# Feed-forward block of layer 1: gate and up projections on x times g, with the factor per token applied later

## Chip, cores and metric

One Trainium2 chip, 8 cores, the same program on each. Each core holds 128 of the 1,024 prompt tokens plus the 128 tokens ahead of them that it needs, and 32 running-stream tokens; nothing passes between the cores. The metric is the device time in microseconds of the slowest core.

## What is computed

Two layers over a model width of 1,024. Layer 0 is a convolution module, layer 1 is attention; each is followed by a feed-forward block of inner width 2,816. The change touches only the feed-forward block of layer 1, with the RMS norm ahead of it:

```python
def rms_norm(x, g):
    y = xf * lax.rsqrt(jnp.mean(xf * xf, axis=-1, keepdims=True) + RMS_EPS)
    return (y * g.astype(jnp.float32)).astype(x.dtype)

def swiglu_ffn(h, w_gate, w_up, w_down):
    return (jax.nn.silu(h @ w_gate) * (h @ w_up)) @ w_down

xp = xp + mp                    # mp: attention through its output projection
xp = xp + swiglu_ffn(rms_norm(xp, g_ffn[i]), w_gate[i], w_up[i], w_down[i])
```

Write r for the factor rsqrt(mean(x*x) + eps) of a token. Then h = x*g*r, and since r is one number per token, h @ w = r * ((x*g) @ w).

## The kernel before

**Layout.** Features lie on the 128 partitions, tokens along the free dimension: x is 8 blocks (KD = 8) of 128 features by the tokens. In layer 1's feed-forward block a core works on NQ = 160 tokens (128 of its own, 32 of the running stream). The constant `rs` holds r for every token, the same on all partitions.

**Products in two parts.** Every float32 operand is split: a high part (`whi`, `xh`, `hid` part 0) that TensorE takes directly, and the rest (`wlo`, `xl`, `hid` part 1). `pair` (L382) is one step over a block of 128 features: one matmul of `whi` with high and low part of x side by side (128x320, written "whi 128x320" in the rows) and one of `wlo` with the high part alone (128x160). The two halves of the PSUM bank are added by VectorE when it reads them (`sum2`, L1022, a reduction over two columns; `add_own`, L1041, adds one half after the other).

**Weights.** There are 176 weight tiles of 128x1024 (`TAGS`, L68). Each goes through three steps: a DMA of 512 KB from SyncE into one of 5 `raw` buffers (L630); a copy by ScalarE into `whi` (`hi`, L659 to 665); a subtraction by VectorE into `wlo` (`low`, L878 to 882). Both run AHEAD = 5 tiles ahead of TensorE. `hi(n)` waits until the DMA has landed and until TensorE is done with tile n-5, whose buffer it overwrites; `low(n)` waits for `hi(n)`; the DMA of tile n+5 waits for `low(n)`.

**PSUM ring.** Four banks in turn: `take` (L326) makes TensorE wait until the tile four places earlier in the ring has been read ("freed").

**Order of the work around the change.** All engines run in the order in which their code is written, each waiting on counters that the others raise.

1. TensorE does the 8 tiles of the output projection of attention, `("wo", d)` (L617). VectorE adds each to x (`add_own`, L1154 to 1157) and between them does `low` of a weight tile. ScalarE does `hi` and the squares of x, two blocks at a time (L858 to 866). GpSimd adds up the squares (L1192 to 1202).
2. TensorE runs 14 `spin` matmuls (L619; they compute nothing that is used), `mean(3)` (four products with a matrix of 1/1024, L408 to 419), and 9 more spins. ScalarE makes r from the mean: Ln, then Exp (`factors`, L681 to 687).
3. VectorE makes `xn` = x*g*r (L1166), ScalarE copies it to `xh` (L870), VectorE subtracts to `xl` (L1163): 8 blocks of each. TensorE starts the first three tiles G0, U0, G1 side by side as the blocks come (`proj2_fresh`, L397).
4. The 22 feed-forward tiles (`ffn`, L746 and L997). For each, gate tile G and up tile U: VectorE sums G into `t1`, does `low` of the tile 5 after G, sums U into `t2`, multiplies silu(t1) by t2 into `af`, does `low` of the tile 5 after U, and subtracts the high part of `af` from it (`hid` part 1). ScalarE does `hi` of the tile 5 after G, silu of `t1`, `hi` of the tile 5 after U, and the copy of `af` to `hid` part 0.
5. The down projection (L436 to 460): 8 output blocks d, each 22 steps over the `hid` tiles, so the first of them (d = 0) needs all 22 tiles, in order. VectorE adds each to x (L1173), SyncE writes y out (L651).

Of the kernel before, what the change touches and what calls it, by code (L numbers as in the profile page):

```python
# [60 lines left out]
BLOCKS = D // P  # L61

# [65 lines left out]
def build(nc):  # L128
# [18 lines left out]
    with ExitStack() as ctx:  # L147
# [17 lines left out]
        with ExitStack() as c:  # L165
            xn = sb("xn", [P, KD, NQ], F32, c)
# [88 lines left out]
        x_part, y_part, q_sum, xn_ready = (sem(n) for n in ("x_part", "y_part", "q_sum", "xn_ready"))  # L255
# [69 lines left out]
        def _(pe):  # L325
# [71 lines left out]
            def proj2_fresh(tags, src, ready, n0):  # L397

                b = [take(t) for t in tags]
                pe.wait_ge(w_lo, N_AT[tags[-1]] + 1)  # L400
                for k in range(KD):
                    pe.wait_ge(ready, n0 + k + 1)
                    for j in range(len(tags)):
                        ins = pair(b[j], tags[j], src, k, 0)
                        if k == KD - 1:
                            ins.then_inc(t_full, 1)

            def mean(e):  # L408

                b = take(("mean", e))  # L410
                w = N_OF[e]
                pe.wait_ge(ss_ready, sums_done(e))
                for z in range(2):
                    ins = nc.tensor.matmul(ps[:, b, 0:w], ones_d[:], ssum[:, z, 0:w], start=(z == 0), stop=(z == 1 and e not in STRAIGHT))  # L414
                if e in STRAIGHT:
                    pe.wait_ge(sq_ready, 4 * (e + 1))
                    for z in range(2):
                        ins = nc.tensor.matmul(ps[:, b, 0:w], ones_d[:], sq[:, 3, z, 0:w], start=False, stop=(z == 1))
                ins.then_inc(t_full, 1)
# [6 lines left out]
            def ffn(l):  # L426
                first = [(w, l, ft) for ft in range(FT) for w in "GU"]
                if l == 0:
                    norm(1, first[0], 0, NT)
                    for t in first[1:]:  # L430
                        proj(t, 0, NT, xh, xl)
                else:
                    proj2_fresh(first[:3], xhl, xl_ready, 3 * KD)
                    for t in first[3:]:
                        proj2(t, xhl)
# [183 lines left out]
            spin(14)  # L619
            mean(3)  # L620
            spin(9)
# [3 lines left out]
        def _(sp):  # L625
# [25 lines left out]
            for d in range(KD):  # L651
                freed(sp, ("out", 1, d))
                sp.dma_start(y_d[:, d, :], x_of(3, d)).then_inc(out_done, 16)
# [4 lines left out]
        def _(act):  # L658
# [87 lines left out]
            def ffn(l, n):  # L746
                nc.scalar.preload_act_table_set("silu_and_others")
                for ft in range(FT):
# [9 lines left out]
                    freed(act, ("G", l, ft))  # L758
# [99 lines left out]
            for d in range(KD):  # L858
                if d < KD - 1:
                    hi(N_AT["wo", d] + AHEAD)  # L860
                j = (d if d == KD - 1 else d - 1) // 2
                if d % 2 == 0 and d or d == KD - 1:
                    freed(act, ("wo", 2 * j + 1))
                    if j == 0:
                        act.wait_ge(ss_ready, sums_done(2))
                    nc.scalar.activation(sq[:, j, :, 0:NQ], x_pair(3, j), ACT.Square).then_inc(sq_ready, 1)
            factors(3)
            for k in range(KD):
                act.wait_ge(xn_ready, k + 1)
                nc.scalar.activation(xh[:, k, 0:NQ], xn[:, k, :], ACT.Copy).then_inc(xh_ready, 1)  # L870
            hi(N_AT["wo", KD - 1] + AHEAD)
# [5 lines left out]
        def _(dve):  # L877
# [119 lines left out]
            def ffn(l, n):  # L997
                for ft in range(FT):
# [7 lines left out]
                    low(N_AT[g] + AHEAD)  # L1006
                    if l == 0:
                        times_rs(t2[ft % 2][:, 0:n], u, n)
                    else:
                        sum2(t2[ft % 2][:, 0:n], u)  # L1010
# [20 lines left out]
            def to_layer1(d):  # L1031

                key = ("out", 0, d)
                full(dve, key)
                a = ps[:, bank(key), 0:NT]
                nc.vector.tensor_tensor(x1[:, d, WIN:SEG], x0[:, d, PAD + S0:PAD + S0 + TS], a[:, S0:S0 + TS], ALU.add)
                nc.vector.tensor_tensor(x1[:, d, :].rearrange("p (s n) -> p s n", s=2)[:, :, 0:P],
                                        x0[:, d, PAD:NE].rearrange("p (s n) -> p s n", s=2),
                                        a.rearrange("p (s n) -> p s n", s=2), ALU.add).then_inc(free(key), 1)

# [113 lines left out]
            for d in range(KD):  # L1154
                add_own(("wo", d), d, x_part)
                if d < KD - 1:
                    low(N_AT["wo", d] + AHEAD)
            dve.wait_ge(rs_ready, 4)


            def xn_low(k):
                dve.wait_ge(xh_ready, 3 * KD + k + 1)
                nc.vector.tensor_tensor(xl[:, k, 0:NQ], xn[:, k, :], f(xh[:, k, 0:NQ]), ALU.subtract).then_inc(xl_ready, 1)  # L1163

            for k in range(KD):
                nc.vector.scalar_tensor_tensor(xn[:, k, :], x_of(3, k), col(C_G["ffn1"] + k), rs[:, 0:NQ], ALU.mult, ALU.mult  # L1166
                                               ).then_inc(xn_ready, 1)
                if k:
                    xn_low(k - 1)
            xn_low(KD - 1)  # L1170
            low(N_AT["wo", KD - 1] + AHEAD)
            ffn(1, NQ)
            for m in range(FT):  # L1173
                for d in ends_in(m):
                    add_own(("out", 1, d), d, y_part)
# [171 lines left out]
```

## Time and profile before

| | us |
|---|---|
| device time of the runs shown | 554.52, 556.48, 624.1; median 556.48 |
| the profiled execution | 554.13 |
| its span on the slowest core (core 2), first to last instruction | 552.2 |
| spans of all cores | 543.8 to 552.2 |
| TensorE matmul busy, of the span | 532.1 (96%) |
| VectorE busy | 408.8 (74%) |
| ScalarE busy | 312.0 (56%) |

The profiled execution's 554.13 us is its own device time; the span is what lies between the first and the last instruction on the slowest core, so 1.9 us lie around it. PE is TensorE's matmuls, PEld its weight loads, DVE is VectorE, ACT is ScalarE, POOL is GpSimd. L12 is line 12 of the kernel; helpers such as `pair` show the line of the instruction that they issue (L334 for every product of weights). All rows below are of core 2.

### The profile page before, as it was taken

Reading aid. Unit: us, or ns where it says so; the run is one execution under the profiler, and the core shown is the slowest. Engines: PE = TensorE matmul, PEld = TensorE weight load, DVE = VectorE, ACT = ScalarE, POOL = GpSimd, SP = SyncE. Lnnn points to the kernel's source line nnn. Section 1 sums busy time; section 2 is a strip of 40 time slices with the busy share of each in tenths; the row PEclk is TensorE's granted clock in tenths of the full one; section 3 lists DMA queues with packets and bytes.
Section 4 is the critical chain, followed back from the end, with each engine's and each line's share of the span. In section 5 each row is a group of like instructions: output and inputs, shape, how many; then the busy total and the mean of one; then the engine's idle time right before and its main releaser. Section 6 shows DMA issues by size and latency. Waiting matters only on the chain.

```text
span 552.2 us, 10990 instructions; the slowest of 8 cores (543.8 to 552.2 us)
## 1 busy us (share of the span) xinstructions
PE 532.1 (96%) x4446; PEld 509.8 (92%) x4446; DVE 408.8 (74%) x729; ACT 312.0 (56%) x520; POOL 48.5 (9%) x80
## 2 busy tenths in 40 slices
PE   6989999798999999999999999978999999999998
PEld 6968887698999999999999999967999999999997
DVE  4677878669776777777555557996878999998662
ACT  6654545685644445445344457886447666666450
POOL 3132534203000000000001110000010000000000
PEclk8889999999999999999999999998999999999999
DMA  8945543306876656666665586300864888878870
GB/s 224 335 157 165 169 163 116 96 13 216 238 238 192 184 177 190 187 192 188 188 183 177 183 292 198 100 1 1 251 207 158 271 287 255 251 261 244 259 220 18
DMA packets 29889, 102.74 MB, mean 186 GB/s; under 512 B 3440, under 2 KB 5488, under 8 KB 29696
## 3 DMA queue, kind: packets, MB, share of 16 engines
q1 hardware_dynamic: 28512, 98.77, 57.5%
q10 hardware_dynamic: 1328, 3.29, 1.9%
q8 instruction: 35, 0.57, 0.4%
q14 instruction: 14, 0.11, 0.1%
HBM read 100.81 MB, written 1.46 MB: 185 GB/s over the span
## 4 chain that ended last, share of the span: by engine, by line
PE 89%; DVE 6%; ACT 2%; DMA 1%; issue 1%; SPq 0%; DVEq 0%; ACTq 0%
PE ps L334 78%; PE ps L477 5%; PE ps L465 2%; DMA x<-x_d 1%; DVE wlo L882 1%; DVE xs L913 1%; DVE sco L1121 1%; PE ps L414 1%; DVE ptl L1136 1%; PE ps L551 1%; PE ps L597 0%; ACT xhl L673 0%; ACT pth L840 0%; DVE sco L1131 0%; PE ps L577 0%
## 5 line engine op out<-in xcount | busy, mean ns | idle before, releaser
L882 DVE TENSOR_TENSOR wlo<-raw,whi 128x1024 fp32r<-128x1024 f32 x176 | 216.8, 1235 | 78.5 <-ACT whi L665 77.9
L665 ACT ACTIVATE whi<-raw 128x1024 fp32r<-128x1024 f32 x176 | 185.1, 1055 | 133.8 <-PE ps L334 126.0
L334 PE MATMUL ps<-xhl,whi 128*128 128x256 f32 (+3 forms) x1440 | 250.9, 307 | 3.6 <-ACT xhl L673 2.3
L334 PEld LDWEIGHTS ps<-xhl,whi 128*128 128x128 f32 x1440 | 209.7, 190 | 8.6 <-ACT xhl L673 3.8
L334 PE MATMUL ps<-xhl,wlo 128*128 128x160 f32 (+3 forms) x928 | 173.5, 266 | 0.0
L334 PEld LDWEIGHTS ps<-xhl,wlo 128*128 128x128 f32 x928 | 147.5, 192 | 0.0
L334 PE MATMUL ps<-hid,whi 128*128 128x256 f32 (+1 forms) x528 | 108.1, 303 | 0.0
L334 PE MATMUL ps<-hid,wlo 128*128 128x256 f32 (+1 forms) x352 | 91.7, 260 | 0.0
L334 PEld LDWEIGHTS ps<-hid,whi 128*128 128x128 f32 x528 | 87.1, 189 | 0.0
L334 PEld LDWEIGHTS ps<-hid,wlo 128*128 128x128 f32 x352 | 66.8, 190 | 0.0
L477 PE MATMUL ps<-xs,dw 128*32 128x256 f32 (+1 forms) x512 | 31.0, 396 | 3.6 <-DVE xs L913 3.6
L477 PEld LDWEIGHTS ps<-xs,dw 128*32 128x32 f32 (+1 forms) x512 | 17.2, 114 | 15.2 <-issue 6.7
L1202 POOL TENSOR_TENSOR ssum<-sq 128x572 f32<-128x572 f32 (+3 forms) x4 | 5.3, 1330 | 264.4 <-ACT sq L778 156.5
L913 DVE COPY xs<-gx 32x284 f32<-32x284 f32 x64 | 26.9, 420 | 1.9
L892 DVE TENSOR_TENSOR t<-ps,rs 128x256 f32<-128x256 f32 x44 | 18.7, 424 | 11.2 <-PE ps L334 9.0
L465 PE MATMUL ps<-ident 128*128 128x128 f32 x130 | 18.9, 308 | 4.8 <-DVE mn L1121 2.5
L465 PEld LDWEIGHTS ps<-ident 128*128 128x128 f32 x130 | 17.8, 220 | 5.4 <-DVE mn L1121 3.0
L1026 DVE TENSOR_REDUCE t<-ps 128x160 f32<-128x320 f32 x44 | 21.3, 484 | 0.6 <-PE ps L334 0.6
L713 ACT ACTIVATE xs<-gx 32x284 f32<-32x284 f32 (+1 forms) x40 | 17.5, 437 | 6.0 <-DVE gx L947 5.2
L765 ACT ACTIVATE hid<-af 128x256 fp32r<-128x256 f32 (+1 forms) x44 | 16.3, 370 | 7.6 <-DVE af L1013 7.1
L1013 DVE TENSOR_TENSOR af<-sl,t 128x256 f32<-128x256 f32 (+1 forms) x44 | 16.5, 376 | 5.3 <-DVE t L892 0.5
L759 ACT ACTIVATE sl<-t 128x256 f32<-128x256 f32 (+1 forms) x44 | 16.0, 364 | 5.8 <-DVE t L1026 3.8
(158 smaller groups left out, 496.2 us busy)
## 6 DMA issues: line engine op xcount, KB each, us to landing
raw<-w_d SPq DMA_DIRECT2D x176, 512.0 KB, 4.6
dw<-dw_d SPq DMA_DIRECT2D x8, 512.0 KB, 5.1
bias<-bias_d ACTq DMA_DIRECT2D x1, 2048.0 KB, 10.1
x<-x_d SPq DMA_DIRECT2D x4, 286.0 KB, 7.3
y_d<-x SPq DMA_DIRECT2D x8, 80.0 KB, 3.7
sbias<-sbias_d ACTq DMA_DIRECT2D x1, 320.0 KB, 6.7
conv_d<-st SPq DMA_DIRECT2D x1, 240.0 KB, 2.2
small<-small_d SPq DMA_DIRECT2D x1, 209.0 KB, 10.1
```

The source lines that it names most:

```text
L334: return nc.tensor.matmul(o, w[:, wc], src, start=start, stop=stop)
L465: nc.tensor.matmul(ps[:, 4, 0:P], ident[:], ident[:], start=True, stop=True)
L477: ins = nc.tensor.matmul(ps[Q * g:Q * (g + 1), b, 0:NT], dw[c % 2][r, g, u, :], xs[c % 2][r, g, SHIFTS * u:SHIFTS * u + NT], start=(u == 0 ...
L665: nc.scalar.activation(whi[wslot(n)][:], raw[n % RAW][:], ACT.Copy).then_inc(w_hi, 1)
L713: nc.scalar.activation(dst, src, ACT.Copy).then_inc(xs_act, 1)
L759: nc.scalar.activation(sl[ft % 2][:, 0:n], t1[ft % 2][:, 0:n], ACT.Silu).then_inc(sl_ready, 1)
L765: nc.scalar.activation(hid[l][:, ft, 0, :], af[ft % 2][:, 0:n], ACT.Copy).then_inc(ah_ready, 1)
L882: nc.vector.tensor_tensor(wlo[wslot(n)][:], raw[n % RAW][:], f(whi[wslot(n)][:]), ALU.subtract).then_inc(w_lo, 1)
L892: nc.vector.tensor_tensor(dst, ps[:, bank(key), 0:n], rs[:, c0:c0 + n], ALU.mult).then_inc(free(key), 1)
L913: nc.vector.tensor_copy(dst, src).then_inc(xs_dve, 1)
L1013: nc.vector.tensor_tensor(af[ft % 2][:, 0:n], sl[ft % 2][:, 0:n], t2[ft % 2][:, 0:n], ALU.mult).then_inc(a_ready, 1)
L1026: nc.vector.tensor_reduce(dst, both, mybir.AxisListType.X, ALU.add).then_inc(free(key), 1)
```

## The change

- The normalised `xn` is gone. During the output projection ScalarE makes `xh` = x*g of each block as soon as it has been added up, and VectorE makes `xl` from the same x (`x_low`, a multiply and subtract in one instruction). Neither needs r.
- TensorE goes from the output projection straight into G0, U0 and G1. G1 lags by two steps, since its PSUM bank comes free last; `mean(3)` stands inside, after step 4. Both spins are left out.
- r is applied in two places: to the gate sum `t1` ahead of silu (a new multiply on VectorE in every one of the 22 tiles, behind the `low` that follows the gate sum), and to the output of the down projection (`add_scaled`: sum of the halves, times r, plus x). The up part is left without its r there: the down projection is linear, so that factor of silu(r*G) * (r*U) can be multiplied in behind it.
- ScalarE's silu waits for that multiply (`g_ready`) and no longer for the gate sum.

```diff
-            def proj2_fresh(tags, src, ready, n0):
+            def proj2_fresh(tags, src, ready, n0, at, between):
+                b = {}
+                for step in range(KD + LAG):
+                    if step < KD:
+                        pe.wait_ge(ready, n0 + step + 1)
+                    for j, t in enumerate(tags):
+                        k = step - (LAG if j == len(tags) - 1 else 0)
+                        if not 0 <= k < KD:
+                            continue
+                        if k == 0:
+                            b[j] = take(t)
+                            pe.wait_ge(w_lo, N_AT[t] + 1)
+                        ins = pair(b[j], t, src, k, 0)
...
+                    if step == at:
+                        between()
...
-                    proj2_fresh(first[:3], xhl, xl_ready, 3 * KD)
+                    b = take(("mean", 3))
+                    proj2_fresh(first[:3], xhl, xl_ready, 3 * KD, 4, lambda: mean(3, b))
...
-            spin(14)
-            mean(3)
-            spin(9)
             ffn(1)
...
             for d in range(KD):
-                freed(sp, ("out", 1, d))
+                sp.wait_ge(y_ready, d + 1)
...
-                    freed(act, ("G", l, ft))
+                    if l == 0:
+                        freed(act, ("G", l, ft))
+                    else:
+                        act.wait_ge(g_ready, ft + 1)
                     nc.scalar.activation(sl[ft % 2][:, 0:n], t1[ft % 2][:, 0:n], ACT.Silu).then_inc(sl_ready, 1)
                     hi(h + 1 + AHEAD)
...
-                if d < KD - 1:
+                if d < KD - 2:
                     hi(N_AT["wo", d] + AHEAD)
...
+                freed(act, ("wo", d))
+                nc.scalar.activation(xh[:, d, 0:NQ], x_of(3, d), ACT.Copy, scale=col(C_G["ffn1"] + d)).then_inc(xh_ready, 1)
...
+            for d in (KD - 2, KD - 1):
+                hi(N_AT["wo", d] + AHEAD)
             factors(3)
...
                     low(N_AT[g] + AHEAD)
+                    if l == 1:
+                        if ft == 0:
+                            dve.wait_ge(rs_ready, 4)
+                        freed(dve, g)
+                        nc.vector.tensor_tensor(t1[ft % 2][:, 0:n], t1[ft % 2][:, 0:n], rs[:, 0:n], ALU.mult).then_inc(g_ready, 1)
...
+            def add_scaled(key, d):
+                sum2(t1[d % 2][:, 0:NQ], key)
+                freed(dve, key)
+                nc.vector.tensor_tensor(t2[d % 2][:, 0:NQ], t1[d % 2][:, 0:NQ], rs[:, 0:NQ], ALU.mult).then_inc(y_part, 1)
+                dve.wait_ge(y_part, d + 1)
+                nc.vector.tensor_tensor(x_of(3, d), x_of(3, d), t2[d % 2][:, 0:NQ], ALU.add).then_inc(y_ready, 1)
...
             for d in range(KD):
                 add_own(("wo", d), d, x_part)
-                if d < KD - 1:
+                if d:
+                    x_low(3, d - 1)
+                if d < KD - 2:
                     low(N_AT["wo", d] + AHEAD)
-            dve.wait_ge(rs_ready, 4)
...
+            x_low(3, KD - 1)
+            for d in (KD - 2, KD - 1):
+                low(N_AT["wo", d] + AHEAD)
             ffn(1, NQ)
             for m in range(FT):
                 for d in ends_in(m):
-                    add_own(("out", 1, d), d, y_part)
+                    add_scaled(("out", 1, d), d)
```

The order of the instructions at the places that the prediction speaks of. First TensorE behind the output projection, before the change: `whi4` and `wlo4` are its last tile, `whi0` is G0, `whi1` is U0.

```order
L334 MATMUL ps<-ohl,whi4 128x320
L334 MATMUL ps<-ohl,wlo4 128x160
L465 MATMUL ps<-ident 128x128 x14
L414 MATMUL ps<-ssum,ones_d 128x160 [waits ss_ready,t_free1]
L414 MATMUL ps<-ssum,ones_d 128x160
L418 MATMUL ps<-sq,ones_d 128x160 [waits sq_ready]
L418 MATMUL ps<-sq,ones_d 128x160
L465 MATMUL ps<-ident 128x128 x9
L334 MATMUL ps<-xhl,whi0 128x320 [waits w_lo,t_free0,xl_ready,t_free3,t_free2]
```

The same place now. `t_free1`, `t_free2` and `t_free3` are the banks of the output projection's tiles 4, 5 and 6.

```order
L334 MATMUL ps<-ohl,whi4 128x320
L334 MATMUL ps<-ohl,wlo4 128x160
L334 MATMUL ps<-xhl,whi0 128x320 [waits t_free2,w_lo,xl_ready,t_free1]
L334 MATMUL ps<-xhl,wlo0 128x160
L334 MATMUL ps<-xhl,whi1 128x320 [waits w_lo,t_free3]
L334 MATMUL ps<-xhl,wlo1 128x160
L334 MATMUL ps<-xhl,whi0 128x320 [waits xl_ready]
```

G0 now starts directly behind the projection and needs only the first block of x; U0 waits for the bank of the last tile but one.

Next VectorE in the first feed-forward tile, before the change.

```order
L1026 TENSOR_REDUCE t1_0<-ps 128x160 [waits t_full]
L882 TENSOR_TENSOR wlo0<-raw0,whi0 128x1024 [waits w_hi]
L1026 TENSOR_REDUCE t2_0<-ps 128x160 [waits t_full]
L1013 TENSOR_TENSOR af_0<-sl_0,t2_0 128x160 [waits t_free3,sl_ready]
L882 TENSOR_TENSOR wlo1<-raw1,whi1 128x1024 [waits w_hi]
L1017 TENSOR_TENSOR hid1<-af_0,hid1 128x160 [waits ah_ready]
```

And now.

```order
L1039 TENSOR_REDUCE t1_0<-ps 128x160 [waits t_full]
L889 TENSOR_TENSOR wlo0<-raw0,whi0 128x1024 [waits w_hi]
L1019 TENSOR_TENSOR t1_0<-t1_0,rs 128x160 [waits t_free2,rs_ready]
L1039 TENSOR_REDUCE t2_0<-ps 128x160 [waits t_full]
L1026 TENSOR_TENSOR af_0<-sl_0,t2_0 128x160 [waits t_free3,sl_ready]
L889 TENSOR_TENSOR wlo1<-raw1,whi1 128x1024 [waits w_hi]
L1030 TENSOR_TENSOR hid1<-af_0,hid1 128x160 [waits ah_ready]
```

The multiply by `rs` stands behind the 128x1024 subtraction, between the two sums.

Last ScalarE in the same tile, now; before, the order is the same, and silu waits for `t_free2`, the gate sum, where it now waits for `g_ready`.

```order
L671 ACTIVATE whi0<-raw0 128x1024 [waits t_full,w_in0]
L768 ACTIVATE sl_0<-t1_0 128x160 [waits g_ready]
L671 ACTIVATE whi1<-raw1 128x1024 [waits t_full,w_in1]
L774 ACTIVATE hid1<-af_0 128x160 [waits a_ready]
```

Silu, and with it the weight copy that stands behind it, can start only when VectorE has done `low` and the multiply.

## Rows read from the trace of the kernel before

**Rows 1.** Chain that ended last, in order of time, its end: start us, us

```profile
405.73 3.16 PE ps L465 x28
...
412.08 137.48 PE ps L334 x1056
```

**Rows 2.** Windows, core 2: stretch, its us, PE, PEld, DVE, ACT, POOL busy, clock, DMA

```profile
460.00:502.00 42.00, 42.00 (x326) 42.00 (x325) 38.55 (x62) 27.05 (x41) 0.00 (x0) 1.00 0.82 252
```

**Rows 3.** Timeline of VectorE, one feed-forward tile, start us, us

```profile
422.52 0.48 DVE L1026 TENSOR_REDUCE t<-ps 128x160 f32<-128x320 f32 x1
422.92 1.21 DVE L882 TENSOR_TENSOR wlo<-raw,whi 128x1024 fp32r<-128x1024 f32 x1
424.06 0.48 DVE L1026 TENSOR_REDUCE t<-ps 128x160 f32<-128x320 f32 x1
424.64 0.33 DVE L1013 TENSOR_TENSOR af<-sl,t 128x160 f32<-128x160 f32 x1
424.88 1.22 DVE L882 TENSOR_TENSOR wlo<-raw,whi 128x1024 fp32r<-128x1024 f32 x1
426.02 0.32 DVE L1017 TENSOR_TENSOR hid<-af,hid 128x160 fp32r<-128x160 f32 x1
426.26 0.48 DVE L1026 TENSOR_REDUCE t<-ps 128x160 f32<-128x320 f32 x1
```

**Rows 4.** Timeline of ScalarE, from the mean to the second feed-forward tile

```profile
410.02 0.39 ACT L684 ACTIVATE rs<-ps,eps 128x160 f32<-128x160 f32 x1 [1.71 <-PE ps L418]
...
416.22 1.28 ACT L747 ACT_TABLE_LOAD   x1
418.08 1.06 ACT L665 ACTIVATE whi<-raw 128x1024 fp32r<-128x1024 f32 x1 [0.58 <-PE ps L334]
...
423.04 0.34 ACT L759 ACTIVATE sl<-t 128x160 f32<-128x160 f32 x1 [0.48 <-DVE t L1026]
423.28 1.04 ACT L665 ACTIVATE whi<-raw 128x1024 fp32r<-128x1024 f32 x1
```

**Rows 5.** Timeline of VectorE, output projection to the end of the gate products

```profile
398.26 1.23 DVE L882 TENSOR_TENSOR wlo<-raw,whi 128x1024 fp32r<-128x1024 f32 x1 [0.74 <-ACT whi L665]
...
401.71 1.49 DVE L882 TENSOR_TENSOR wlo<-raw,whi 128x1024 fp32r<-128x1024 f32 x1
...
405.43 1.80 DVE L882 TENSOR_TENSOR wlo<-raw,whi 128x1024 fp32r<-128x1024 f32 x1
...
410.81 0.68 DVE L1166 SCALAR_TENSOR_TENSOR xn<-x,small,rs 128x160 f32<-128x160 f32 x2 [3.01 <-ACT rs L687]
...
418.03 0.49 DVE L1026 TENSOR_REDUCE t<-ps 128x160 f32<-128x320 f32 x1 [0.56 <-PE ps L334]
419.18 1.23 DVE L882 TENSOR_TENSOR wlo<-raw,whi 128x1024 fp32r<-128x1024 f32 x1 [0.66 <-ACT whi L665]
...
506.12 0.32 DVE L1017 TENSOR_TENSOR hid<-af,hid 128x160 fp32r<-128x160 f32 x1
```

**Rows 6.** Timeline of GpSimd, second sum of squares

```profile
405.27 0.87 POOL L1202 TENSOR_TENSOR ssum<-ssum,sq 128x320 f32<-128x320 f32 x1 [3.15 <-ACT sq L866]
```

**Rows 7.** Timeline of TensorE, the mean

```profile
408.73 0.71 PE L414 MATMUL ps<-ssum,ones_d 128*128 128x160 f32 x4
409.28 0.71 PE L418 MATMUL ps<-sq,ones_d 128*128 128x160 f32 x4
409.82 2.17 PE L465 MATMUL ps<-ident 128*128 128x128 f32 x18
```

**Rows 8.** Windows as in group 2, around stretches in which TensorE waited

```profile
12.00:16.00 4.00, 3.98 (x16) 3.85 (x17) 3.57 (x4) 2.80 (x4) 1.26 (x1) 0.50 1.00 325
107.40:111.00 3.60, 1.97 (x18) 2.00 (x17) 2.76 (x8) 3.56 (x9) 0.00 (x0) 1.00 0.02 5
369.20:371.20 2.00, 0.02 (x2) 0.01 (x1) 1.94 (x10) 0.67 (x3) 0.00 (x0) 1.00 0.00 0
372.40:375.60 3.20, 3.20 (x18) 2.83 (x17) 1.97 (x8) 0.85 (x4) 0.00 (x0) 0.50 0.00 0
```

More of the change, by code:

```diff
@@ L61 @@
 BLOCKS = D // P
+LAG = 2
 def ffn_order(l):
@@ L164, in build @@
             ql = sb("ql", [P, KD, OWN], F32R, c)
-        with ExitStack() as c:
-            xn = sb("xn", [P, KD, NQ], F32, c)
         sb("x0_room", [P, KD * NE])
@@ L254, in build @@
             "xh_ready", "xl_ready", "sq_ready", "ss_ready", "rs_ready"))
-        x_part, y_part, q_sum, xn_ready = (sem(n) for n in ("x_part", "y_part", "q_sum", "xn_ready"))
+        x_part, y_part, q_sum, y_ready = (sem(n) for n in ("x_part", "y_part", "q_sum", "y_ready"))
+        g_ready = sem("g_ready")
         xs_dve, xs_act, xs_pool, dw_in = sem("xs_dve"), sem("xs_act"), sem("xs_pool"), [sem(f"dw_in{i}") for i in range(2)]
@@ L395, in proj2, with mean @@
                 ins.then_inc(t_full, 1)
-            def proj2_fresh(tags, src, ready, n0):
[L399 to L404, printed above, removed]
+            def proj2_fresh(tags, src, ready, n0, at, between):
[11 more added lines that the diff above has]
+                        ins = pair(b[j], t, src, k, 0)
                         if k == KD - 1:
                             ins.then_inc(t_full, 1)
-            def mean(e):
-                b = take(("mean", e))
+                    if step == at:
+                        between()
+            def mean(e, b=None):
+                b = take(("mean", e)) if b is None else b
                 w = N_OF[e]
@@ L858, in _ @@
             for d in range(KD):
-                if d < KD - 1:
+                if d < KD - 2:
                     hi(N_AT["wo", d] + AHEAD)
[L861 to L864, printed above, removed]
+                freed(act, ("wo", d))
+                nc.scalar.activation(xh[:, d, 0:NQ], x_of(3, d), ACT.Copy, scale=col(C_G["ffn1"] + d)).then_inc(xh_ready, 1)
+                if d % 2 == 1:
+                    if d == 1:
                         act.wait_ge(ss_ready, sums_done(2))
-                    nc.scalar.activation(sq[:, j, :, 0:NQ], x_pair(3, j), ACT.Square).then_inc(sq_ready, 1)
+                    nc.scalar.activation(sq[:, d // 2, :, 0:NQ], x_pair(3, d // 2), ACT.Square).then_inc(sq_ready, 1)
+            for d in (KD - 2, KD - 1):
+                hi(N_AT["wo", d] + AHEAD)
             factors(3)
[L868 to L871, printed above, removed]
             ffn(1, NQ)
@@ L1155, in _ @@
                 add_own(("wo", d), d, x_part)
-                if d < KD - 1:
+                if d:
+                    x_low(3, d - 1)
+                if d < KD - 2:
                     low(N_AT["wo", d] + AHEAD)
-            dve.wait_ge(rs_ready, 4)
[L1161 to L1171, printed above, removed]
+            x_low(3, KD - 1)
+            for d in (KD - 2, KD - 1):
+                low(N_AT["wo", d] + AHEAD)
             ffn(1, NQ)
```

## Prediction

> **What bounds the kernel now.** I read the chain that ended last first, from its end. Its last piece is one unbroken run of 1,056 products of TensorE from 412.08 us, 137.48 us long [rows 1]: gate, up and down projection of the last feed-forward block, nothing waited for. That is 528 pairs (whi, wlo) of 0.2604 us; a projection of 8 pairs takes 2.08 us, a feed-forward tile (gate and up) 4.17 us. Ahead of it stand the spins from 405.73 us: the last product of the output projection ended there, so 6.35 us pass without useful products, but for the mean, which takes 1.09 us (from its first product to the spins behind it) [rows 1, 7]. This gap is what the change can win, at most about 5.3 us.
>
> Then I looked at who is close behind TensorE. In a window in the middle of the gate and up products TensorE is busy 42.00 of 42 us, VectorE 38.55, ScalarE 27.05 [rows 2]. VectorE has 8% to spare, or 0.34 us in a tile of 4.17 us. So a multiply for each tile must be looked at not as a sum but as a chain: who waits for whom within a tile [rows 3, 4].
>
> **Part 1: the early start.** Costs of x_low first: the same form (multiply by a column, 128x160) takes 0.38 us and two take 0.68, so one more delays VectorE by 0.30 [rows 5]. During the output projection VectorE does eight of them. Five stand ahead of the addition of tile 6, which before is done when the low at 405.43 begins; 1.5 us, of which about 0.6 falls into the 0.74 us that VectorE waited for whi at 398.26 [rows 5]. GpSimd's two sums of squares also hold up a low: the one beside the sum at 405.27 took 1.80 instead of 1.22, the one at 401.71 1.49 [rows 5, 6]. Before, only the first of these (0.27) lay ahead of tile 6's addition; now x is squared earlier, and I expect both there and each to hit nearly in full, about 0.55 each, 0.8 more. Its bank is free at about 405.5 + 0.9 + 0.8 = 407.2.
>
> The Trainium skill, "SBUF — State Buffer", section "SBUF: two separate sides", says that a VectorE operation with two SBUF inputs and a GpSimd operation exclude each other for the whole instruction. By that, the low at 405.43 would have lost the 0.71 us that GpSimd's sum still had to run; the row shows 0.58. With the page's value for both, the bank would be free 0.3 us later and the end as well.
>
> TensorE does one pair of G0 at 405.73 and waits until 407.2 for the bank of U0. Twelve pairs bring it through step 4 to 410.3, the mean to 411.4; G0's last pair is the seventh after that, 413.3, and G1's, the last of the three tiles, the eleventh, 414.3. Before, they ended at 412.08 + 24 x 0.26 = 418.3. So TensorE is 4.0 us ahead here; the rest of the 5.3 goes to the wait for the bank.
>
> **Part 2: the multiply in every tile.** On VectorE a short operation on 160 columns delays the next by 0.24 us (426.02 to 426.26). Its whole tile before, without waits, takes 3.74 us (422.52 to 426.26) [rows 3]. With the multiply it is 3.98, still under TensorE's 4.17: on VectorE alone the multiply would be hidden. But silu now waits for it, the multiply stands behind a low, and on ScalarE the weight copy of the up tile stands behind silu. The chain of one tile, with starts of rows:
> - gate sum to low: 0.40 (422.52 to 422.92) [rows 3]
> - low to multiply: 1.14 (as 422.92 to 424.06)
> - multiply until silu starts: 0.32 + 0.04 (duration as at 426.02; silu at 423.04 started 0.04 after the gate sum's end) [rows 3, 4]
> - silu to the weight copy: 0.24 (423.04 to 423.28)
> - weight copy to the low that needs it: 1.04 + 0.04 (the low at 419.18 followed the copy of 418.08 so) [rows 4, 5]
> - low to the subtraction of hid: 1.14; from there to the next gate sum: 0.24 [rows 3]
>
> Sum 4.60 us, and the next gate sum starts the same chain. Each link is an engine working in its written order, so no tile can be shorter, however early TensorE is. Before, silu needed only the gate sum: the copy of 423.28 was ready at 424.32, 0.56 before the low that wanted it (424.88), and the chain was VectorE's alone. So the block changes its bound, from TensorE at 4.17 to this chain at 4.60, 0.43 us per tile. TensorE may be three tiles ahead (four banks), and then waits for VectorE to free one.
>
> The multiply itself is not in the trace. The nearest rows are the subtraction of hid (0.32) and af (0.33), both two SBUF operands of the same size, so I take 0.32; bounds are 0.24 (the distance of two such) and 0.48 (the sum from PSUM). Over 20 tiles that is -1.6 to +3.2 us.
>
> Now the dates. ScalarE: mean at 411.4, Ln, Exp 0.8 (0.39 and one like it) and the table 1.28 [rows 4]: free at 413.6, when G0 is done. Its copy then starts the chain in the middle: 1.08 + 1.14 + 0.36 + 0.24 + 1.08 + 1.14 + 0.24 = 5.28 us later the second gate sum, at 418.9. Before it was at 422.5: still 3.6 us ahead. Twenty more tiles take 92.0 us: last gate sum at 510.9, last hid part 4.36 later, done at 515.6. Before, that hid part was done at 506.4 [rows 5].
>
> **Part 3: the wait moves into the down projection.** Its first output needs all 22 hid tiles. TensorE before reached the 22nd, pair 374, at 412.08 + 373 x 0.2604 = 509.2, 2.8 after it was ready. Now the pair starts at 515.6, so the 155 pairs from there on are late by 6.4 us. TensorE gets its bank for that output when the last gate sum but one is read, at 506.8, does 21 pairs until 512.3, and then stands 3.3 us.
>
> After a wait of 2.0 us at 369.2 the granted clock fell to 0.50, that is 1.2 instead of 2.4 GHz, from 372.4 to 375.6; in the stretch 107.4 to 111, in which TensorE stood 1.6 us, it stayed at 1.00 [rows 8]. So I count the clock as lost behind 3.3 us: 3.2 us at half speed, 1.6 us. Bounds: nothing, and 2.0 us (the four us at 0.50 from 12 on) [rows 8].
>
> **Part 4: the end.** The last output is summed, multiplied and added where before it was added twice: one step more, of 0.58 (424.06 to 424.64, sum to the operation that needs it) [rows 3], on the path. SyncE's outputs follow y_ready instead of the bank: nothing.
>
> **Costed at nothing:** the squares and xh on ScalarE beside the output projection, hidden because each waits for an addition of VectorE anyway and ScalarE then had gaps; the two weight copies and lows moved behind x_low (their tiles U1 and G2 are wanted only after 414.3, and they are done by about 412). The removed spins kept the clock up; without them TensorE waits some 1.2 us at 406, less than the 1.6 that did no harm.
>
> **Sum.** 6.4 + 1.6 + 0.6 = 8.6 us more: 554.13 + 8.6 = 562.7 by the profiled execution. That execution lies 0.4 below the lowest run and 2.35 below the median; I add 0.8 and forecast 563.5 us, or 1.3% over the median. A measurement of this kernel tells about 2%, or 11 us, from no change, so I expect a small loss that counts as the same.
>
> **Rivals.**
> 1. The chain doesn't bind and TensorE stays the bound. For it: VectorE alone fits, 3.98 against 4.17. Then the 4.0 us ahead stay, less 0.6 at the end: 554.13 - 3.4 = 550.7, or 551.5 by the runs. Against it: the order of the code, in which the copy cannot pass silu. Chance 0.08.
> 2. TensorE's clock swings in the gate and up products, since TensorE now waits 0.43 us in each tile for banks. At half the clock a tile takes 8.33 us instead of 4.17, so TensorE becomes the bound again when it spends more than a fifth of the time there; at half of the time a tile takes 4.17 / 0.75 = 5.56 us, 0.96 over the chain, 20 us in all: 584. It counts as slower (by 11 us) from about a quarter of the time on. For it: the fall after 369.2. Against it: the clock stayed at 1.00 through 107.4 to 111, where TensorE was busy 1.97 of 3.60 us, far less than the 9 parts in 10 here [rows 8]. Chance 0.10. The Trainium skill, "TensorE: Matmul & The Clock Gate", section "A second HAM failure mode: psum-queue depth-cycling", describes just this: micro-idles while cycling through PSUM banks made the clock swing between its two levels. The trace has no stretch of such short waits for banks that lost the clock.
> 3. The change doesn't do what it says: G0 to G1 start no earlier, because the blocks of x or the banks come later than I work out. Each us of it adds one to all that follows; with 3 us lost, 566.5. For it: VectorE runs 1.5 us behind TensorE there already. Chance 0.04.
>
> **How the numbers follow.** Forecast 0.78, rivals 0.08, 0.10 and 0.04. The forecast's own range is 558 to 567.5: the clock from 0 to 2.0 instead of 1.6, the multiply from -1.6 to +3.2, a us each way for part 1. The range 556 to 569 leaves out rival 1 and most of rival 2, with little of the forecast. Slower by over 2% (567.6 and more): 0.09 of rival 2, 0.03 of the forecast, 0.01 of rival 3. Faster by over 2% would need twice the whole gap: 0.01.
>
> **What would show it.** Right: gate sums of VectorE 4.6 us apart throughout, each up tile's low waiting some 0.6 us for ScalarE's copy, TensorE with idle time ahead of most tiles and a wait of 3 us once in the down projection with the clock at half behind it. Gate sums 4.17 apart and TensorE unbroken would show rival 1; 0.50 in the clock's windows between 415 and 507, rival 2; G0's first sum later than 415, rival 3. If the gate sums are at neither distance, a link of the chain is priced wrong.

## The result and the profile after

The changed kernel takes 564.57 us (median of 6 runs, 562.17 to 567.18), against 556.14 for the kernel before in runs beside it. The ratio is 1.0156 with a 95% interval of 1.0120 to 1.0192: a small loss, inside the 2% that count as the same. Some executions of either kernel, such as the one of 624.1 us in the table of the kernel before, are slower on some cores by several per cent and more, and the ratios leave them out. The profiled execution took 564.63 us; its slowest core is core 5 with a span of 562.8 us. Rows are of core 5 where nothing else is said; where a time is set against the kernel before, it is core 2 of both (spans 552.2 and 561.2 us).

The chain that ended last, its end (start us, us), answers to [rows 1]:

```profile
407.74 3.35 PE ps L334 x24
...
418.23 1.23 DVE wlo L889
422.81 1.23 DVE wlo L889
...
509.90 1.23 DVE wlo L889
515.99 43.59 PE ps L334 x310
```

The unbroken piece of 1,056 products is gone. Between 418 and 516 us the chain runs through VectorE's lows of the up tiles, one per tile, 4.58 us apart (the rows between are left out); TensorE is back on it only for the last 310 products (155 pairs). The waits between 414 and 520 us say who waits for whom (engine, line, releaser: us in total, times, longest):

```profile
ACT sl L768 <- DVE t L1019: 46.1, 22, 2.1
DVE wlo L889 <- ACT whi L671: 13.5, 24, 1.1
PEld ps L334 <- DVE t L1039: 6.8, 17, 0.4
PE ps L334 <- DVE t L1039: 3.5, 16, 0.2
...
PE ps L334 <- DVE hid L1030: 3.1, 1, 3.1
```

ScalarE's silu (L768) waits for the multiply (L1019) in all 22 tiles, VectorE's low then for ScalarE's copy, and TensorE for VectorE: for a bank in 16 or 17 tiles, and once, 3.1 us long, for the last hid part. One tile on VectorE answers to [rows 3]:

```profile
424.19 0.49 DVE L1039 TENSOR_REDUCE t<-ps 128x160 f32<-128x320 f32 x1
424.59 1.22 DVE L889 TENSOR_TENSOR wlo<-raw,whi 128x1024 fp32r<-128x1024 f32 x1
425.72 0.32 DVE L1019 TENSOR_TENSOR t<-t,rs 128x160 f32<-128x160 f32 x1
425.96 0.49 DVE L1039 TENSOR_REDUCE t<-ps 128x160 f32<-128x320 f32 x1
426.55 0.33 DVE L1026 TENSOR_TENSOR af<-sl,t 128x160 f32<-128x160 f32 x1
427.40 1.23 DVE L889 TENSOR_TENSOR wlo<-raw,whi 128x1024 fp32r<-128x1024 f32 x1 [0.52 <-ACT whi L671]
428.54 0.32 DVE L1030 TENSOR_TENSOR hid<-af,hid 128x160 fp32r<-128x160 f32 x1
428.78 0.48 DVE L1039 TENSOR_REDUCE t<-ps 128x160 f32<-128x320 f32 x1
```

ScalarE at the start of the block (the table of silu, then the first copy) and in the same tile answers to [rows 4]:

```profile
413.03 1.28 ACT L753 ACT_TABLE_LOAD   x1
414.32 1.06 ACT L671 ACTIVATE whi<-raw 128x1024 fp32r<-128x1024 f32 x1
...
426.08 0.34 ACT L768 ACTIVATE sl<-t 128x160 f32<-128x160 f32 x1 [2.12 <-DVE t L1019]
426.32 1.04 ACT L671 ACTIVATE whi<-raw 128x1024 fp32r<-128x1024 f32 x1
```

Read the two together: the multiply runs from 425.72 to 426.04, silu starts at 426.08, the copy of the up tile's weights stands behind silu and ends at 427.36, and the low that needs it starts at 427.40, 0.52 us after VectorE was free for it. The next gate sum begins 4.59 us after this one (424.19 to 428.78).

The windows show the clock (stretch, its us, busy us of PE, PEld, DVE, ACT, POOL, granted clock, DMA's busy share and GB/s), as [rows 2, 8] do before:

```profile
418.00:506.00 88.00, 84.63 (x628) 81.59 (x627) 75.88 (x134) 47.70 (x79) 0.00 (x0) 1.00 0.77 228
...
516.00:522.00 6.00, 6.00 (x25) 6.00 (x26) 4.55 (x6) 3.00 (x4) 0.00 (x0) 0.50 0.63 182
522.00:523.00 1.00, 1.00 (x7) 1.00 (x7) 0.00 (x0) 0.99 (x1) 0.00 (x0) 0.66 0.98 401
523.00:560.00 37.00, 36.56 (x282) 36.37 (x280) 23.52 (x33) 13.78 (x13) 0.00 (x0) 1.00 0.57 169
```

Through the tiles the clock stays at full speed although TensorE stops for a bank in most of them. Behind the wait of 3.1 us it is at half, 1.2 GHz, for 6 us and part of a seventh. That long it is on core 5 alone; the next stretch holds the same place of core 2 and core 5:

```profile
500.00:526.00 26.00, 22.47 (x158) 21.89 (x157) 21.33 (x35) 15.76 (x21) 0.00 (x0) 0.93 0.79 241
...
500.00:526.00 26.00, 22.45 (x147) 21.89 (x146) 19.92 (x32) 14.66 (x20) 0.00 (x0) 0.87 0.80 237
```

A mean of 0.93 over 26 us is 1.8 us lost, and all cores but core 5 have 0.93; 0.87 is 3.4.

The start of the block, which prediction part 1 is about. VectorE's lows in the output projection, as [rows 5]:

```profile
399.78 1.23 DVE L889 TENSOR_TENSOR wlo<-raw,whi 128x1024 fp32r<-128x1024 f32 x1 [1.55 <-ACT whi L671]
401.81 1.22 DVE L889 TENSOR_TENSOR wlo<-raw,whi 128x1024 fp32r<-128x1024 f32 x1
...
405.88 1.22 DVE L889 TENSOR_TENSOR wlo<-raw,whi 128x1024 fp32r<-128x1024 f32 x1
```

ScalarE ahead of the first of these lows:

```profile
398.69 1.06 ACT L671 ACTIVATE whi<-raw 128x1024 fp32r<-128x1024 f32 x1 [1.95 <-DMA raw<-w_d]
```

GpSimd's two sums of squares beside them, as [rows 6]:

```profile
402.56 1.20 POOL L1214 TENSOR_TENSOR ssum<-sq 128x320 f32<-128x320 f32 x1 [78.24 <-ACT sq L875]
406.57 1.25 POOL L1214 TENSOR_TENSOR ssum<-ssum,sq 128x320 f32<-128x320 f32 x1 [2.81 <-ACT sq L875]
```

TensorE's first product of U0, which follows the first pair of G0:

```profile
407.74 0.42 PE L334 MATMUL ps<-xhl,whi 128*128 128x320 f32 x1 [1.36 <-DVE x L1068]
```

The lows kept their 1.22 us; it is GpSimd's sums that got longer, from 0.88 and 0.87 to 1.20 and 1.25. The wait of 1.36 us for U0's bank is there, but it follows the 1.55 us that VectorE waited at 399.78 for a copy whose weights ScalarE got late from the DMA (the copy at 398.69, 1.95 us).

Where the time went, on core 2: the first gate sum came 4.2 us earlier than before (413.86 against 418.03), the second 3.1 us earlier (419.44 against 422.52), and the last hid part began 9.4 us later (515.54 against 506.12). The early start is there. From the second gate sum to the last hid part it is then 96.1 us where it was 83.6, and TensorE, which before came to that hid part 2.8 us after it was ready, now waits for it. Half a us of these dates is not the change's: the first product of the output projection, from which on the two kernels differ, starts at 389.62 on core 2 where it started at 389.10 (over all cores of the two profiles from 381.9 to 391.3). From that product to the end of the span core 2 needs 171.6 us where it needed 163.1, 8.5 us more; the span grew by 9.0.

### The profile page after: what moved, and what is told of

Its sections match the earlier page's. It is cut to its first block, busy times and chain, and to the rows that moved or that the text cites. A ratio compares the mean times of both kernels' runs of the same rounds, so it can differ in the third digit from the quotient of the medians.

```text
span 562.8 us, 10921 instructions; the slowest of 8 cores (553.6 to 562.8 us)
## 1 busy us (share of the span) xinstructions
PE 534.3 (95%) x4400; PEld 508.1 (90%) x4400; DVE 414.3 (74%) x751; ACT 307.8 (55%) x520; POOL 49.1 (9%) x80
## 4 chain that ended last, share of the span: by engine, by line
PE 66%; DVE 20%; ACT 7%; DMA 4%; issue 2%; SPq 1%; DVEq 0%; ACTq 0%
PE ps L334 57%; DVE wlo L889 11%; ACT whi L671 5%; PE ps L486 5%; DMA raw<-w_d 4%; DVE t L1039 2%; DVE xs L920 1%; DVE sco L1142 1%; DVE hid L1030 1%; DVE t L1019 1%; PE ps L474 1%; DVE ptl L1157 1%; PE ps L560 1%; PE ps L606 0%; PE ps L422 0%
## 5 line engine op out<-in xcount | busy, mean ns | idle before, releaser
L334 PE MATMUL ps<-hid,whi 128*128 128x256 f32 (+1 forms) x528 | 111.3, 309 | 3.3 <-DVE hid L1030 3.1
L334 PE MATMUL ps<-hid,wlo 128*128 128x256 f32 (+1 forms) x352 | 92.9, 264 | 0.0
L334 PEld LDWEIGHTS ps<-hid,whi 128*128 128x128 f32 x528 | 89.0, 193 | 3.7 <-DVE hid L1030 3.3
L334 PEld LDWEIGHTS ps<-hid,wlo 128*128 128x128 f32 x352 | 68.8, 195 | 0.0
L768 ACT ACTIVATE sl<-t 128x256 f32<-128x256 f32 (+1 forms) x44 | 16.2, 369 | 47.9 <-DVE t L1019 46.1
L1039 DVE TENSOR_REDUCE t<-ps 128x160 f32<-128x320 f32 x52 | 25.2, 485 | 7.9 <-PE ps L334 7.9
L894 DVE SCALAR_TENSOR_TENSOR xhl<-x,small,xhl 128x286 fp32r<-128x286 f32 (+3 forms) x32 | 19.7, 642 | 1.9 <-ACT xhl L679 1.1
L1232 POOL COPY xs<-gx 32x284 f32<-32x284 f32 (+1 forms) x24 | 16.4, 682 | 25.1 <-DVE gx L954 24.2
L474 PE MATMUL ps<-ident 128*128 128x128 f32 x84 | 13.4, 327 | 4.8 <-DVE mn L1142 2.5
```

The costliest lines, as they stand in the source:

```text
L334: return nc.tensor.matmul(o, w[:, wc], src, start=start, stop=stop)
L474: nc.tensor.matmul(ps[:, 4, 0:P], ident[:], ident[:], start=True, stop=True)
L894: nc.vector.scalar_tensor_tensor(xl[:, k, 0:n], x_of(e, k), col(C_G[NORMS[e]] + k), f(xh[:, k, 0:n]), ALU.mult, ALU.subtract).then_inc(xl_ ...
L1039: nc.vector.tensor_reduce(dst, both, mybir.AxisListType.X, ALU.add).then_inc(free(key), 1)
L1232: nc.gpsimd.tensor_copy(dst, src).then_inc(xs_pool, 1)
```

## The experiments

Ten runs. The theory: the multiply makes the tile a chain through VectorE and ScalarE (multiply, silu, copy, low), in written order, and the chain sets 4.58 us. The rivals: VectorE simply has too much work; TensorE's short waits cost clock; the early start is worth little. Ratios are to the kernel before, run beside each; rows are of the slowest core of each run.

**The multiply ahead of the low.** VectorE does the same work, but silu gets its operand a low earlier.

```diff
-                    low(N_AT[g] + AHEAD)
                     if l == 1:
...
                         nc.vector.tensor_tensor(t1[ft % 2][:, 0:n], t1[ft % 2][:, 0:n], rs[:, 0:n], ALU.mult).then_inc(g_ready, 1)
+                    low(N_AT[g] + AHEAD)
```

> Changed kernel with the multiply by r placed directly behind the gate sum, ahead of the low of the tile 5 after G. Chain theory: silu can start 0.95 us after the gate sum and the up tile's weight copy is ready before its low; VectorE alone then takes 0.59 + 0.24 + 1.14 + 0.59 + 0.24 + 1.14 + 0.24 = 4.18 us per tile, TensorE 4.17. Gate sums 4.17 to 4.2 us apart, no wait of 3 us in the down projection, no lost clock: 552 to 554.5 us. Rival (VectorE is simply too full, its work per tile is what binds): work per tile is the same or larger, gate sums stay 4.6 us apart and the time at 563 to 566.

Measured: ratio 0.9923 (0.9887 to 0.9960), a small gain. VectorE's tiles stand 4.10 us apart, and TensorE runs its last 1,030 products without a stop, 4.16 us a tile: it came to them earlier, and VectorE is still catching up. VectorE's timeline of one:

```profile
455.78 0.48 DVE L1039 TENSOR_REDUCE t<-ps 128x160 f32<-128x320 f32 x1
456.30 0.32 DVE L1018 TENSOR_TENSOR t<-t,rs 128x160 f32<-128x160 f32 x1
...
459.88 0.49 DVE L1039 TENSOR_REDUCE t<-ps 128x160 f32<-128x320 f32 x1
```

The multiply that needs the sum follows it after 0.52 us (a low that doesn't need it after 0.40), somewhat less than expected. With no operation more or less, the loss became a gain: the order costs it, not the amount of work.

**ScalarE's copy ahead of silu.** VectorE's order stays as in the changed kernel.

```diff
                     else:
+                        hi(h + 1 + AHEAD)
                         act.wait_ge(g_ready, ft + 1)
                     nc.scalar.activation(sl[ft % 2][:, 0:n], t1[ft % 2][:, 0:n], ACT.Silu).then_inc(sl_ready, 1)
-                    hi(h + 1 + AHEAD)
+                    if l == 0:
+                        hi(h + 1 + AHEAD)
```

> Changed kernel with the weight copy of the up tile ahead of silu on ScalarE; VectorE's program is untouched, the multiply still stands behind the low. Chain theory: VectorE alone takes 3.98 us per tile, TensorE binds at 4.17: 552.5 to 554.5 us, gate sums 4.17 us apart, VectorE no longer waiting 0.5 us in each tile for the up tile's copy. Rival (VectorE too full, or the multiply late for silu whatever ScalarE's order): 4.6 us apart, 563 to 566.

Measured: ratio 0.9917 (0.9886 to 0.9948). VectorE's timeline, one tile:

```profile
456.10 0.48 DVE L1041 TENSOR_REDUCE t<-ps 128x160 f32<-128x320 f32 x1
...
458.70 1.22 DVE L891 TENSOR_TENSOR wlo<-raw,whi 128x1024 fp32r<-128x1024 f32 x1
...
460.07 0.48 DVE L1041 TENSOR_REDUCE t<-ps 128x160 f32<-128x320 f32 x1
```

The low no longer waits, and the tile takes 3.97 us: VectorE's own work with the multiply, which the prediction put at 3.98. It keeps to that until it has caught up with TensorE; from 480 us on its tiles stand 4.16 us apart. The window shows TensorE unbroken (columns as above):

```profile
420.00:500.00 80.00, 80.00 (x617) 80.00 (x617) 76.97 (x141) 52.40 (x81) 0.00 (x0) 1.00 0.85 262
```

One link cut at either of two places, on either engine, and the 4.58 is gone. Both times lie under the expected ones by 1 to 4 us, in part because the early start is worth more than was expected (the next run).

**Without the multiply.** The gate then goes without its r; the output's r stays.

```diff
-                    if l == 0:
-                        freed(act, ("G", l, ft))
-                    else:
-                        act.wait_ge(g_ready, ft + 1)
+                    freed(act, ("G", l, ft))
...
-                        freed(dve, g)
-                        nc.vector.tensor_tensor(t1[ft % 2][:, 0:n], t1[ft % 2][:, 0:n], rs[:, 0:n], ALU.mult).then_inc(g_ready, 1)
```

> Changed kernel without the multiply ahead of silu: the gate is not scaled by r, silu waits for the gate sum as in the kernel before. What is left is the early start and the scaling of the output. Both theories: TensorE at 4.17 us per tile, 552 to 554 us, that is 2 to 4 us under the kernel before; the early start alone is worth that. If it is at 556 or above, the early start gains nothing and part 1 of the prediction is wrong.

Measured: ratio 0.9913 (0.9878 to 0.9947). That is what the early start with its longer tail is worth alone, 0.9% or 4.8 us of 556, somewhat more than the 2 to 4 expected. The two kernels above, which have the multiply, lie within 0.1% of it: where the chain is open, 22 multiplies cost nothing that shows.

**One more operation on VectorE, where it waits.** A maximum of the multiply's form, its result unused, between `af` and the up tile's low.

```diff
+                    if l == 1:
+                        nc.vector.tensor_tensor(qtmp[:, 0, :], sl[ft % 2][:, 0:n], sl[ft % 2][:, 0:n], ALU.max)
                     low(N_AT[u] + AHEAD)
```

> Changed kernel with one more VectorE operation of the multiply's size (128x160, result unused) in each of the 22 tiles, between af and the up tile's low, where VectorE waits 0.52 us for ScalarE's copy. Chain theory: it fits into that wait, gate sums stay 4.59 us apart, time 563.5 to 565.5 us. Rival (VectorE's work per tile binds): 0.24 us more per tile, gate sums 4.83 us apart, 569 to 571 us.

Measured: ratio 1.0111 (1.0050 to 1.0173), no more than the changed kernel's 1.0156 (1.0120 to 1.0192); the times, 559.56 to 562.66 us, lie under the expected ones, and the distance of the tiles is what decides. VectorE's timeline:

```profile
456.05 0.48 DVE L1041 TENSOR_REDUCE t<-ps 128x160 f32<-128x320 f32 x1
...
456.88 0.32 DVE L1029 TENSOR_TENSOR qtmp<-sl 128x160 f32<-128x160 f32 x1
457.49 1.23 DVE L889 TENSOR_TENSOR wlo<-raw,whi 128x1024 fp32r<-128x1024 f32 x1 [0.28 <-ACT whi L671]
```

The operation takes 0.24 us of the wait, 0.52 before and 0.28 now, and the gate sums stay 4.58 us apart. So VectorE's load is not what sets the tile.

**The chain alone, in the kernel before.** The early start is left out: before, with a maximum of `t1` with itself where the multiply is, and silu waiting for it.

```diff
-                    freed(act, ("G", l, ft))
+                    if l == 0:
+                        freed(act, ("G", l, ft))
+                    else:
+                        act.wait_ge(g_ready, ft + 1)
...
+                    if l == 1:
+                        freed(dve, g)
+                        nc.vector.tensor_tensor(t1[ft % 2][:, 0:n], t1[ft % 2][:, 0:n], t1[ft % 2][:, 0:n], ALU.max).then_inc(g_ready, 1)
```

> Kernel before, early start not made, with one VectorE operation (t1 = max(t1, t1), same size, same values) put where the changed kernel has its multiply, behind the low that follows the gate sum, and silu waiting for it. Chain theory: the chain alone makes the loss: 5.28 us from the first weight copy behind G0 to the second gate sum, then 20 tiles of 4.58, so the last hid part at 519.6 on the core of the trace instead of 506.4, the down projection's 22nd pair 10.4 us late, 1.7 to 3.3 us of lost clock: 566 to 570 us, 1.02 to 1.025 of the kernel before. Rival (the loss comes from the other edits, x_low and the squares inside the output projection or the scaling of the output): 555 to 557.

Measured: ratio 1.0223 (1.0183 to 1.0262), as expected: without the early start the loss is larger than the changed kernel's. Its waits between 414 and 520 us are those of the changed kernel:

```profile
ACT sl L763 <- DVE t L1013: 46.1, 22, 2.1
...
PE ps L335 <- DVE hid L1024: 3.1, 1, 3.1
```

**The same with the copy ahead of silu.** The edit on ScalarE is that of the second experiment.

> The same as e4_before_chain, and the up tile's weight copy ahead of silu on ScalarE. Chain theory: VectorE takes 3.98 us per tile, TensorE binds again, and the added operation costs nothing: 554 to 556.5 us, the kernel before within 0.4%. Rival (the operation's work on VectorE is what costs): as e4_before_chain.

Measured: ratio 0.9966 (0.9940 to 0.9992). The 2.2% are gone. The end of its chain that ended last is the piece of [rows 1] to within 0.01 us:

```profile
412.51 137.49 PE ps L335 x1056
```

That the ratio lies 0.3% under 1 has no counterpart in this piece, and I don't explain it.

**Spins in the wait of the down projection.** 26 ahead of the 22nd step of the first output.

```diff
+                        if l == 1 and d == 0 and ft == FT - 1:
+                            spin(26)
                         if d == 0:
```

> Changed kernel with 26 spins (0.11 us each, 2.9 us) of TensorE ahead of the 22nd step of the first output of the down projection, where it stands 3.1 us. If the clock lost behind that wait costs what its rows say, 1.7 us on most cores and 3.4 on the slowest are won back: 561 to 563.2 us, clock at 1.00 from 516 on. Rival (the clock falls because of the many short waits in the tiles ahead, not of this one): clock at 0.50 in the tiles or behind the spins as before, time unchanged at 564 to 565, or longer where the spins outlast the wait.

Measured: ratio 1.0129 (1.0092 to 1.0166), inside what was expected, but its interval overlaps the changed kernel's, and the trace shows that the edit was badly sized. The end of the chain:

```profile
511.45 5.84 PE ps L476 x52
517.29 40.27 PE ps L334 x310
```

The 155 pairs take 40.27 us here (39.76 or 40.27 on the eight cores) instead of 41.6 to 43.6, at a granted clock of 1.00 on all of them; but the last hid part was done at 514.54, and the spins end 2.75 us later, which is more than the clock gives back on most cores.

**13 spins, beside the changed kernel again.** The same edit with `spin(13)`, and on the same chip the kernel after as it is.

> The kernel after, with 13 spins (2.9 us by 52 spin products in 5.84 us of the run with 26 spins) ahead of the 22nd step of the first down projection output. The 26 spins ended 2.75 us after the last hid part was there, so that run gave the won clock back to the spins; 13 should end before it. Theory (the half clock behind the wait is lost time): from the end of the last hid part to the end of the last product 40.3 to 40.4 us, granted clock 1.00, on every core, where the kernel after needs 42.15 on most cores and 43.6 on one: 1.8 us less on the slowest core, a ratio of 0.995 to 0.998 to the kernel after run beside it, about 1.012 to the kernel before. Rival (the clock falls anyway, or the last products are held up by something else, weights or VectorE): 42 us remain and the ratio to the kernel after is 1.00.

> The kernel after, unchanged, on the chip of the run with 13 spins, to be compared with it directly. Expected as measured first: 1.012 to 1.019 of the kernel before. From the end of the last hid part to the end of the last product 41.6 to 43.6 us by core, with the granted clock at 0.50 behind the wait.

Measured: 1.0092 (1.0059 to 1.0125) with the spins, 1.0145 (1.0067 to 1.0223) without. The end of the chain with the spins:

```profile
513.42 1.23 DVE wlo L891
514.94 40.54 PE ps L334 x310
```

It follows the last hid part at once (it ended at 514.89), takes 40.03 or 40.54 us on the eight cores, and the clock there is 1.00 on all of them; in the kernel beside it the same piece takes 41.62 to 43.14 us at 0.93 and, on one core, 0.87. So the clock behind the wait is 1.6 to 2.6 us of the loss. The timed runs agree in direction (1.0092 / 1.0145 = 0.995); their intervals overlap, and the trace carries this verdict.

**The mean in a bank of its own.** On top of the copy ahead of silu: `mean(3)` in PSUM bank 5 outside the ring with a counter of its own, after step 6 instead of 4, and G1 four steps behind G0 instead of two, so that TensorE need not wait at U0.

```diff
-LAG = 2
+LAG = 4
...
-                    b = take(("mean", 3))
-                    proj2_fresh(first[:3], xhl, xl_ready, 3 * KD, 4, lambda: mean(3, b))
+                    proj2_fresh(first[:3], xhl, xl_ready, 3 * KD, 6, lambda: mean(3, 5))
```

> e2_copy_first, and the mean in a PSUM bank of its own, outside the ring of four, so that G0, U0 and G1 take the banks of the output projection's tiles 4, 5 and 6 instead of 5, 6 and 7; G1 lags by four steps, the mean stands after step 6. If the wait of 1.3 us for U0's bank is the last useful part of the gap, TensorE goes from the projection into G0 and U0 without a wait: 1.0 to 1.4 us under e2_copy_first, 548.5 to 550 us, 0.988 to 0.991 of the kernel before. Rival (the blocks of x come too late as well, so the wait moves to xl): within 0.3 us of e2_copy_first.

Measured: ratio 0.9915 (0.9890 to 0.9940), just short of the expected gain and the same as without the edit (0.9917). There was little to win: in the profile of the copy ahead of silu TensorE waits for U0's bank on three cores only (1.1, 0.3 and 0.2 us), and not on the slowest. And the mean comes later, which VectorE's timeline shows:

```profile
413.01 0.49 DVE L1046 TENSOR_REDUCE t<-ps 128x160 f32<-128x320 f32 x1 [0.47 <-PE ps L335]
415.95 1.23 DVE L896 TENSOR_TENSOR wlo<-raw,whi 128x1024 fp32r<-128x1024 f32 x1 [2.45 <-ACT whi L671]
```

The first low waits 2.45 us instead of 0.90; TensorE's lead covers it. In both kernels TensorE runs from the mean to its last product without a stop on every core, so neither has anything left to gain from an earlier date on VectorE or ScalarE.

## Why the prediction was right, and where it wasn't

The time (563.5 forecast, 564.57 measured) rests on part 2, and part 2 held. Its dates against core 2, and core 5 where that differs:

| step of the prediction | forecast | core 2 | core 5 |
|---|---|---|---|
| second gate sum | 418.9 | 419.44 | 419.61 |
| one tile, gate sum to gate sum | 4.60 | 4.58 | 4.58 |
| 22nd pair of the first down output | 515.6 | 515.91 | 515.99 |
| late against before | 6.4 | 6.7 | |
| TensorE stands | 3.3 | 3.1 | 3.1 |
| lost to the clock behind it | 1.6 | 1.8 | 3.3 |
| longer tail | 0.58 | 0.53 | 0.53 |
| sum | 8.6 | 9.0 (span 552.2 to 561.2) | |

The loss to the clock is 42.10 or 43.59 less the 40.27 us that the same products took with 26 spins ahead of them; against the 40.54 of the run with 13 spins it is 1.6 and 3.1. Of the 6.7 us and of the sum 0.5 are the later start of core 2's output projection, which is chance; the change itself comes to 8.5. The tail is the distance from the end of TensorE's last product to the start of the last addition, 0.91 after and 0.38 before.

**Part 1: the step that failed is "each to hit nearly in full, about 0.55 each, 0.8 more".** Both sums of squares did fall beside a low, but the low had started first (0.75 and 0.69 us earlier), and then it was GpSimd that waited. In [rows 5, 6] GpSimd was first, and the low took 1.80. The 0.8 us on VectorE were never there, on any core: every low there took 1.20 to 1.23 us. The wait at U0 came all the same on five of the eight cores, 0.4 to 1.4 us, just those on which VectorE's lows had waited for late weights in the output projection (0.16 to 1.55 us in all); cores 1, 6 and 7 had neither wait. So the forecast of 407.2 for the bank was nearly met (407.60 on core 2, 407.74 on core 5) by luck. The sum had the late weights only as the 0.74 us of the kernel before, of which `x_low` was to take up 0.6; on core 2 the lows now wait 0.89 us, and the projection began 0.52 later, which together make up for the missing 0.8. That late weights make the wait at U0 is read off this coincidence; no run held weights back. In the other profiles the two mostly go together too, but waits of 0.2 to 0.3 us stand on cores without late weights as well (0.21 on core 7 with the copy ahead of silu, 0.24 on core 3 with the multiply ahead of the low). The Trainium skill, "SBUF — State Buffer", section "SBUF: two separate sides", says that whichever of the two starts first holds the shared ports for the whole instruction. The trace agrees on who waits: first come, first served, in both kernels. Of the time that the low still had to run, 0.47 and 0.53 us, GpSimd lost 0.32 and 0.38, not all.

**Part 2, the mechanism shown.** The chain is not only read off the trace: opening it on VectorE (4.10 us a tile) or on ScalarE (3.97) turns the loss into a gain, adding work beside it makes the tile no longer, and putting it into the kernel before brings 2.2% that go again with the copy ahead of silu.

**Part 3, the right mechanism with too small a size on the slowest core.** The half clock came as forecast, 1.8 us on most cores, inside the bounds of 0 to 2.0. On core 5 it was 3.3 us, outside them. The bounds were taken from a few stretches of one core in one execution; the runs show the loss at several sizes. On four of eight cores it was the larger one in the profile of the chain in the kernel before (the last piece took 43.1 to 43.5 us there, 41.6 to 42.1 on the others), and on one core of the run with one more operation there was none.

**The range.** "558 to 567.5" does not follow from the bounds named beside it: 563.5 less 1.6, 1.6 and 1 is 559.3, and 563.5 plus 0.4, 3.2 and 1 is 568.1. The measured 564.57 lies inside either.

**The rivals.** The first (TensorE stays the bound, 551.5) is what the two reordered kernels do, at 0.992 of before (549.97 to 551.24 and 548.51 to 550.84 us); the argument against it, that the copy cannot pass silu, is the one that decided. The second (the clock swings in the tiles) didn't come: 1.00 from 418 to 506 us on all eight cores. The Trainium skill, "TensorE: Matmul & The Clock Gate", section "A second HAM failure mode: psum-queue depth-cycling", describes a kernel in which short stops of TensorE between banks made the clock swing. The trace shows no swing here, with waits for banks of 0.2 to 0.4 us in most tiles. The third (the early start doesn't come) is refuted by the first gate sum 4.2 us earlier, and by the 0.9% without the multiply.

The version to keep is the changed kernel with one of the two reorderings: 0.8% faster than before, and by the ratios to before, not run side by side, 2.3 to 2.4% faster than the change as it was made. The 0.8%, too, is inside the 2% that count as the same, but its intervals exclude 1.

## What to carry to other kernels

An operation that fits into an engine's free time can still bind a loop: follow it through the engines that wait for it, in the order in which their code is written, and sum the links from one tile's start to the next; here 3.98 us of VectorE's work became 4.58 because a weight copy stood behind the instruction that had to wait. Before giving up such a change, look for work in that queue that doesn't need the late operand, and put it ahead of the wait. A wait of TensorE is to be priced with the half clock behind it, and as a range: behind the same 3.1 us it was nothing on one core, 1.6 to 1.8 us on most and up to 3.3 on some.

## What the runs showed of the hardware that was not expected

- The half clock behind the same wait of 3.1 us has more than one length: 1.8 us were lost on seven cores of the changed kernel and 3.3 on one. On core 3 of the run with one more operation nothing was lost: after a wait of 3.12 us, which ended at 510.89, the last 155 pairs took 40.54 us, and the clock stayed at 1.00:

```profile
500.00:526.00 26.00, 22.69 (x174) 22.30 (x173) 22.52 (x36) 15.93 (x20) 0.00 (x0) 1.00 0.80 256
```

  What decides it stays open. Spins that fill the wait keep the clock at 1.00 on all eight cores, in both runs that had them.
- At a granted clock of 1.00 the same products of weights don't always take the same time: in the profile of the kernel before, the 528 pairs at the end took 135.7 us on cores 0, 1, 4 and 6 and 137.5 on the others, 1.3% apart; with 13 spins the last 155 pairs took 40.03 us on cores 0, 4 and 7 and 40.54 on the others. With the copy ahead of silu there is no such split: the last 515 pairs took 133.87 or 133.88 us on all eight cores. No experiment was made on this.
- VectorE and GpSimd side by side: the one that starts second loses 0.27 to 0.58 us here, 0.66 to 0.82 of what the first still has to run (four pairs: two of the kernel before, two of the changed one).
